# Token statistics from a row copy of the tokens, two load buffers for the first tile's spectra, gate products at two places

**Profile.** The page is one execution under the profiler, slowest core; times in us unless marked ns, Lnnn a source line. Parts: engine busy times, 40 slices in busy tenths (PEclk is TensorE's granted clock), DMA queues, the critical chain, the costliest instruction groups (busy, mean ns, idle before and its releaser), DMA issues.

```text
span 1266.2 us, 15074 instructions; the slowest of 8 cores (1240.3 to 1266.2 us)
## 1 busy us (share of the span) xinstructions
PE 1162.0 (92%) x5534; PEld 887.0 (70%) x5534; DVE 734.4 (58%) x1255; ACT 431.0 (34%) x794; POOL 362.9 (29%) x295
## 2 busy tenths in 40 slices
PE   5969999999996999989999899999999999998897
PEld 1336687888875788878777777777777777776443
DVE  5366549856763356656547456573656747565622
ACT  2245533423434533332232423323243332422100
POOL 1133310011002111100345353453444435443300
PEclk9978788889998999999999999999999999999877
DMA  9920021111011211010423323333242423318900
GB/s 274 322 71 1 1 67 50 34 55 55 31 44 46 80 42 38 25 35 1 143 93 96 104 88 117 100 104 99 94 124 96 116 84 101 119 50 234 272 1 33
DMA packets 56791, 112.00 MB, mean 88 GB/s; under 512 B 7432, under 2 KB 27338, under 8 KB 55566
## 3 DMA queue, kind: packets, MB, share of 16 engines
q1 hardware_dynamic: 47086, 84.65, 21.0%
q0 software_dynamic: 5120, 16.78, 4.6%
q10 hardware_dynamic: 4512, 9.60, 2.6%
HBM read 90.63 MB, written 20.39 MB: 88 GB/s over the span
## 4 chain that ended last, share of the span: by engine, by line
PE 59%; DVE 16%; issue 9%; POOL 5%; SPq 4%; DMA 4%; ACT 2%; DVEq 0%; ACTq 0%; POOLq 0%
PE pj L142 37%; PE quad L1686 4%; PE quad L525 4%; SPq L682 3%; PE pj L778 3%; POOL buffer L2032 2%; PE quad L812 2%; DMA buffer<-scratch_yh 2%; DVE buffer L1302 2%; DVE buffer L1927 2%; PE tr L2122 1%; PE tr L803 1%; PE quad L2136 1%; DVE buffer L1282 1%; PE tr L319 1%
## 5 line engine op out<-in xcount | busy, mean ns | idle before, releaser
L142 PE MATMUL pj<-buffer,buffer 128*128 128x512 f32 (+2 forms) x3216 | 727.0, 384 | 26.3 <-DVE buffer L1302 13.9
L142 PEld LDWEIGHTS pj<-buffer,buffer 128*128 128x128 f32 (+1 forms) x3216 | 568.6, 193 | 152.6 <-issue 16.3
L1900 DVE SCALAR_TENSOR_TENSOR buffer<-pj,buffer,buffer 128x504 f32<-128x504 f32 (+1 forms) x72 | 51.3, 712 | 188.8 <-ACT buffer L1794 188.7
L1794 ACT ACTIVATE buffer<-pj,buffer 128x512 f32<-128x512 f32 (+1 forms) x72 | 54.2, 752 | 276.2 <-PE pj L142 276.2
L743 POOL TENSOR_TENSOR buffer<-buffer,buffer 128x1024 fp32r<-128x1024 f32 x20 | 48.1, 2407 | 310.7 <-ACT buffer L1001 310.7
L2025 POOL TENSOR_TENSOR buffer<-buffer,buffer 128x1024 fp32r<-128x1024 f32 x31 | 73.7, 2378 | 131.7 <-ACT buffer L1779 131.5
L1171 DVE SCALAR_TENSOR_TENSOR buffer<-pj,buffer,buffer 128x504 f32<-128x504 f32 (+2 forms) x52 | 35.5, 683 | 117.9 <-ACT buffer L1015 117.5
L1015 ACT ACTIVATE buffer<-pj,buffer 128x512 f32<-128x512 f32 (+1 forms) x52 | 37.8, 727 | 194.2 <-PE pj L142 162.2
L525 PE MATMUL quad<-buffer,buffer 128*128 128x256 f32 (+1 forms) x320 | 73.4, 374 | 19.2 <-POOL buffer L575 19.2
L525 PEld LDWEIGHTS quad<-buffer,buffer 128*128 128x128 f32 x320 | 58.6, 197 | 38.4 <-issue 31.8
L2032 POOL DMA_INDIRECT buffer<-scratch_f_spec,buffer x64 | 63.9, 998 | 74.5 <-DVE buffer L1957 34.4
(11 more groups left out here) (197 smaller groups left out, 1419.3 us busy)
## 6 DMA issues: line engine op xcount, KB each, us to landing
buffer<-in_w_in SPq DMA_DIRECT2D x52, 512.0 KB, 3.7
scratch_f_spec<-buffer SPq DMA_DIRECT2D x64, 256.0 KB, 2.4
buffer<-in_x_t SPq DMA_DIRECT2D x4, 2048.0 KB, 29.2
buffer<-in_ada_w SPq DMA_DIRECT2D x4, 2048.0 KB, 26.5
buffer<-in_w_out ACTq DMA_DIRECT2D x8, 1024.0 KB, 17.1
buffer<-in_filt_w SPq DMA_DIRECT2D x33, 128.0 KB, 2.3
buffer<-in_ada_w SPq DMA_DIRECT2D x8, 512.0 KB, 4.8
buffer<-scratch_h_net SPq DMA_DIRECT2D x32, 128.0 KB, 2.5
```

What stands on the lines that cost most here:

```text
L142: ins = pe.matmul(out, w[:, a, k], x[b][:, k, at:at + width], start=(k == 0 and n == 0), stop=(k == KT - 1 and n == 2))
L1794: act.activation(conv_of(job), bank(job), ACT.Identity, bias=c[:, 3:4], scale=c[:, 1:2]).then_inc(S["cv_mid"], 1)
L1900: done(dve.scalar_tensor_tensor(a[:, :, 1:GRID_W], b[:, :, 0:GRID_W - 1], c[:, 0:1], a[:, :, 1:GRID_W], ALU.mult, ALU.add), "tap_mid")
```

**Starting point.**

| what | value |
|---|---|
| time, median of 3 runs | 1259.51 us (1253.77 to 1263.63) |
| the profiled execution's own time | 1267.95 us |
| its span on the slowest core, core 2 | 1266.2 us (all cores: 1240.3 to 1266.2) |
| TensorE busy | 1162.0 us, 92% |
| VectorE, ScalarE, GpSimd busy | 734.4, 431.0, 362.9 us |
| mean granted TensorE clock, cores 2 and 3 | 0.931 and 0.928 |
| the same, the other six cores | 0.960 to 0.966 |

**Task.**

```python
def rmsnorm(u, w):
    uf = u.astype(jnp.float32)
    uf = uf * lax.rsqrt(jnp.mean(uf * uf, axis=-1, keepdims=True) + EPS)
    return uf.astype(u.dtype) * w
...
shift_x, scale_x, gate_x = jnp.split(s_lat @ ada_w[l] + ada_b[l], 3, axis=-1)
p_x = (rmsnorm(x, norm_w[l]) * (1.0 + scale_x[:, None]) + shift_x[:, None]) @ w_in[l]
p_c = (rmsnorm(hc, norm_w[l]) * (1.0 + scale_c) + shift_c) @ w_in[l]
y_sc, hf_c, hb_c = ssd_mixer(p_c[..., COL_XBC:COL_DT], p_c[..., COL_DT:COL_ZH], seq_conv, *ssd_p, h0, h0)
y_sx, _, _ = ssd_mixer(p_x[..., COL_XBC:COL_DT], p_x[..., COL_DT:COL_ZH], grid_row_conv, *ssd_p, hf_c, hb_c)
y_hx = hyena_mixer(p_x[..., COL_HY:], grid_row_conv, *hy_p)
x = x + gate_x[:, None] * (merge_groups(p_x, y_sx, y_hx, gnorm_w[l]) @ w_out[l])
return rmsnorm(x, final_norm_w)
```

**Patch.**

**Statistics.** Each token block of 128 is loaded a second time as rows (128 tokens by 1024 channels, 512 KB; 18 such loads, into two buffers `tokens_row` in turn). ScalarE squares a row block and sums along the row into `roots` in one instruction; GpSimd adds EPS and raises to -0.5. The squares by channel block, GpSimd's adds, TensorE's square sums and VectorE's mean are gone. SyncE's `load_row(n)` waits until block n - 2 has been squared. The next quarter's spread stands inside `project_dt`, ahead of its last two blocks.

**Order of loads and of two VectorE steps.** The small constants are issued ahead of all tokens, and `dk` and `ones` are made behind the quarters.

**Spectra of tile 0.** Two load buffers in turn; `first_fwd` has its own place, which a finished scratch region leaves free (hence the wait on `st_mm`). On ScalarE the exponentials of batch b + 1 stand ahead of the copies of batch b, here and in the other tiles; on GpSimd folds 0 to 2 stand ahead of `split(13)`.

**Gate products.** The two of an iteration stand at two places: one ahead of the own outputs' work, one behind `keep_states`.

The diff, cut to its core:

```diff
@@ constants
-SQUARES_AT = [REST_AT + TOK + n for n in (7744, 8256, 8768, 9280, 9792, 12064)]
+FIRST_FWD_AT = REST_AT + TOK + 9376
+SQUARES_AT = [REST_AT + TOK + 7744 + n * D for n in range(2)]
@@ class Opening
+    def load_row(self, sp, n):
+        after(sp, self.S["sq_done"], n - 1)
+        sp.dma_start(self.tokens_row[n % 2], self.t["x_rows"][n] if n < CTX_AT else self.t["ctx_rows"][n - CTX_AT]).then_inc(self.row_in[n % 2], 16)
...
-        sp.dma_start(self.tokens(0), t["x_t"][0]).then_inc(self.keep["x_in"][0], 16)
+        self.load_row(sp, 0)
+        self.load_row(sp, 1)
         for n in range(KT // 2):
+            if n == 1:
+                self.load_row(sp, 2)
+                self.load_row(sp, 3)
             sp.dma_start(self.ada[:, 2 * n:2 * n + 2], t["ada_w"][2 * n:2 * n + 2, :, 0:2 * D].rearrange("k p n -> p k n")).then_inc(self.ada_in[n], 16)
...
-        for k in range(2, 5):
-            modulation(k)
-        pe.wait_ge(S["prep"], 2)
-        self.square_sums(pe, 0)
-        for k in range(5, KT):
+        for k in range(2, KT):
             modulation(k)
...
-    def square(self, act, q, k):
...
-        act.activation(out[:, 0:self.width(q)], self.tokens(q)[:, k], ACT.Square, scale=D ** -0.5).then_inc(self.S["sq_done"], 1)
+    def square(self, act, n):
+        act.wait_ge(self.row_in[n % 2], 16 * (n // 2 + 1))
+        row = self.tokens_row[n % 2]
+        act.activation(row, row, ACT.Square, scale=D ** -0.5, accum_out=self.keep["roots"][:, n:n + 1]).then_inc(self.S["sq_done"], 1)
...
-    def add_squares(self, pool, q):
...
-    def mean(self, dve, q):
...
     def powers(self, pool, q):
...
+        pool.wait_ge(self.S["sq_done"], self.chunks(q)[-1] + 1)
+        pool.tensor_scalar(out, out, EPS, None, ALU.add).then_inc(self.S["mean_done"], 1)
         pool.wait_ge(self.S["mean_done"], n)
@@ class Spectra
     def buffer(self, ct, b):
-        return self.number(ct, b) % 2 if ct else 0
+        return self.number(ct, b) % 2
...
@@ ssd, SyncE
-        for q in FIRST[1:]:
-            load_x(q)
         for dst, src in ((tri, t["k_tri"][:, 0:2]), (strict, t["k_tri"][:, 2:4]), (taps, t["ssd_taps"]), (dk, t["d_skip"]),
                          (bias, t["dt_bias"][0].partition_broadcast(P)), (a_neg, t["a_log"][0].partition_broadcast(P))):
             sp.dma_start(dst, src).then_inc(S["consts"], 16)
+        load_x(0)
+        for q in FIRST[1:]:
+            rows = O.chunks(q)
+            for n in rows[0:2]:
+                O.load_row(sp, n)
+            load_x(q)
+            for n in rows[2:]:
+                O.load_row(sp, n)
...
+                sp.wait_ge(S["st_mm"], 5 * 3 + 3)
                 spectra.load_table(sp)
@@ ssd, TensorE
-            project_dt(q, (lambda: O.square_sums(pe, FIRST[n + 1])) if 0 < n < QUARTERS else None)
-            if n == 0:
-                O.square_sums(pe, FIRST[1])
-            if n < QUARTERS:
-                O.spread(pe, FIRST[n + 1])
+            project_dt(q, (lambda: O.spread(pe, FIRST[n + 1])) if n < QUARTERS else None)
@@ ssd, ScalarE
-                squares = 2 * (k - KT // 2) if q == 0 else 2 * k
-                if q < QUARTERS and 0 <= squares < KT:
-                    for m in range(2):
-                        O.square(act, after_it, squares + m)
+                if k < len(rows):
+                    O.square(act, rows[k])
...
             if early:
                 spectra.window(act, 0, 0)
+                spectra.window(act, 0, 1)
                 spectra.keep_parts(act, 0, 0, st)
-                spectra.window(act, 0, 1)
...
@@ ssd, VectorE
-        dve.wait_ge(S["consts"], 16 * 6)
-        done(dve.tensor_tensor(dk[:, 0], dk[:, 0], dk[:, 1], ALU.add), "v_step")
-        done(dve.memset(ones, 1.0), "v_step")
...
+            if n == 1:
+                dve.wait_ge(S["consts"], 16 * 6)
             if n:
                 convolve((0, FIRST[n - 1]))
         convolve((0, FIRST[-1]))
+        done(dve.tensor_tensor(dk[:, 0], dk[:, 0], dk[:, 1], ALU.add), "v_step")
+        done(dve.memset(ones, 1.0), "v_step")
...
             if k == 1:
                 softplus_in()
+            if k < GATE_AT:
+                gate_product(2 * k - 2)
             if early:
...
                 keep_states(tail)
+            if k < GATE_AT:
+                gate_product(2 * k - 1)
             if more:
                 convolve((k, 1))
...
-            if k < GATE_AT:
-                gate_product(2 * k - 2)
-                gate_product(2 * k - 1)
@@ hyena, ScalarE
                 if tail:
+                    spectra.window(act, ct, 1)
                     keep_spectrum(ct, 0)
-                    spectra.window(act, ct, 1)
```

101 lines of the change are left out of this document (37 added, 64 removed).

**Effect.** Change in run time: -3.1%.

| | before | after |
|---|---|---|
| time, median of 4 runs each | 1256.64 us | 1213.82 us (1211.95 to 1229.04) |
| ratio, 95% interval | | 0.9689 (0.9588 to 0.9791) |
| profiled execution, and its span | 1267.95 and 1266.2 us | 1214.98 and 1213.2 us |
| the same kernel again, in a later set of runs | | ratio 0.9659 (0.9605 to 0.9713) |

The forecast was 1223 us, a ratio of 1223 / 1259.51 = 0.971, with a range of 1207 to 1244. First the page of the kernel after: span and busy time.

The account below looks back on a forecast made before the run. TensorE, busy 92% of the span, bounds the kernel from about 165 us; before, VectorE's late start and serial quarter chains. Gains 8.4 + 14.9 + 8.2 + 5 = 36.5 us give 1223 us, range 1207 to 1244.

Parts of the forecast that it names:

- The start: Opening until VectorE's first token step: starts at 59.9 instead of 68.30 us, a gain of 8.4 us, bounds 5.4 to 10.4.
- the layers' gain: Later filter layers at the start: without GpSimd's adds their 6.44 us should fall to 4.30; 0 to 2 us, not counted.
- The quarters: Quarters 0 to 2 of the token work: 14.7, 16.2 and 16.2 us, a gain of 14.9 us, bounds 0 to 20.
- ScalarE waits 1.3: Each quarter's row loads, landing 3.7 us after issue: ScalarE waits 1.3 us for the third block, none for the fourth.
- the spread: Spread of the roots on TensorE in each quarter: 1.5 us, right after GpSimd's steps, six step-size matmuls at 0.28 us following.
- The first rival: Quarters give nothing back: refills queue behind token loads, TensorE stays at its lower clock, loop 20 us; 1238 us, chance 0.20.
- The spectra: First tile's spectra: fold ahead of split removes the second transform's 7.67 us wait and 1.86 us slowness; net gain 8.2 us.
- The 1.3 us charged for the third fold: First tile's spectra: third fold comes late behind other ScalarE work, a loss of 1.3 us (0 to 3).
- The gate products: Two products per iteration, set apart where VectorE mostly idles: gain 5 us, bounds 0 to 7.2 from TensorE's waits.
- Later tiles: Exponentials ahead of copies in the later tiles: cost and gain nothing; bounds a gain of 3.3, a loss of 2 us.
- Lower clock for long: Rival over much of the run: a denser opening prolongs the 0.81 clock, costing 54 us; 1278 us, chance 0.05.
- the signs named ahead: First token step about 60 us, quarters 15 to 16, ScalarE idle about 1.3, output matmuls' waits below 2 together.

Follow-up runs that it names:

- `b_consts`: Kernel before, with only the small constants issued ahead of later token loads and VectorE's two small steps moved behind the quarters: first token step at 66.1 us, 2.3 earlier.
- `pool_adds`: Kernel after, plus eight GpSimd additions of 128x512 on unused data during the filter layers: first token step at 63.2 us, 6 us later.
- `x_ahead`: Kernel after, with all token loads issued ahead of row block 6: ratio to the kernel before 0.9792, quarters 0 to 2 of 31.4, 17.1 and 18.2 us.
- `rows4`: Kernel after, with four row buffers in place of two, loads in the same order: ratio to the kernel before 0.9658, quarters 0 to 2 of 16.6, 14.3, 14.3 us.
- `fold0`: Kernel after, with GpSimd's order in iteration 6 as before (fold 0, split, folds 1 to 4): that iteration takes 60.5 to 61.3 us.
- `win0`: Kernel after, with ScalarE's copies ahead of the exponentials again in the first tile's spectra: iteration 6 takes 51.2 to 51.6 us, against 52.8.
- `gate_together`: Kernel after, with both gate products of an iteration behind the third convolution again: iteration 4 takes 40.9 us against 38.3; 6 us in all.

**Why the prediction was right, and where it was wrong.**

**The sum.** 36.5 us forecast; 37.3 in the stages that the forecast counted on (11.2 + 10.0 + 9.3 + 6.8). That they agree is luck: the quarters gave 4.9 and the spectra 1.4 less than forecast, the start and the iterations 2.8 and 4.3 more, both above their stated bounds. The median time fell by 42.8 us, of which 4.6 lie behind iteration 6, where no edit explains them.

**The start** was mis-sized: the step that set aside the layers' gain ("I do not count that (0 to 2 us)"). The terms on core 0 against core 2 of the kernel before are the square sums' 3.66, the rows' pace 12.16 - 10.38 = 1.78, the constants' 3.1 (68.30 - 65.20, of which `b_consts` showed 2.3), and 33.98 - 31.00 = 2.98 for the layers: 11.5 us. The fourth is the one left out; 2.1 of it are steps that stood beside GpSimd's additions, which `pool_adds` shows to stretch them, and the other 0.8 no run separates.

**The quarters** failed at two steps. The first is rows C and D: "ScalarE waits 1.3", then "no wait". The waits came to 2.50, 2.46 and 2.95 us on core 0, which is 1.2, 1.2 and 1.7 more; quarters 0 to 2 came 1.2, 1.1 and 2.2 us above the forecast's 14.7, 16.2 and 16.2. The queue was not empty: on core 0 quarter 2's tokens, issued at 67.51, landed 11.9 us later, and row C of quarter 1 went out at 76.71. `x_ahead` shows that this is the smaller part (0.3 to 0.6 us); the refill itself, 4.1 us, and the fourth square, which then waits as well, are the larger. `rows4`, which takes the waits away, goes to 14.3, below the 14.9 that the forecast leaves without its 1.3. The second is the spread, which the loop runs as soon as GpSimd is done, with six matmuls at 0.28 us left behind it. On TensorE it stands behind the matmuls ahead of it too, and these wait for the copies behind the third square: the spread started 2.5 to 2.6 us after the roots were done, the last six matmuls ahead of it at 0.47 us each. The first rival, refills behind token loads and TensorE at the low level, priced 3.8 us on a quarter; both parts occurred in part, and came to 1 to 2 us.

**The spectra** were right in their mechanism (`fold0`) and in the 1.89 us of the second transform. The 1.3 us charged for the third fold was too small by 1.4, and `win0` shows what was not priced: VectorE's combine, behind the copies that the exponentials hold up.

**The gate products** were right in place: 5 us forecast, 6 by `gate_together`. The bound of 7.2 was too low, as it was read on core 2 alone; on core 0, at nearly the full clock, the same waits were 9.7 us, and fell by 5.9. The other 3 us of the 9.3 stay open.

**Later tiles:** no gain and no loss that the runs can tell, as forecast. **Lower clock for long:** it did not come; the granted clocks of the profiled execution are 0.964 to 0.977. Of the signs named ahead, the first token step came earlier (57.2 against about 60), two of three quarters were longer than 15 to 16 us, ScalarE waited more than 1.3 us, and the waits of the output and step-size matmuls together stayed above 2 us, since that of the step-size sums (L856) grew to 2.9.

**What to carry to other kernels.**

When a wait is put on an in-order engine, follow every instruction behind it to the engine that waits for that one, not only the chain that the wait is on: here waits of 2.5 and 3.0 us for a row cost quarters 1 and 2 3.0 and 4.1 us, with the copies queued behind them, the step-size matmuls behind those and the spread behind these, at a granted clock of 0.90 and 0.85 in place of 1.00. A statistic from a second copy of the data trades engine work for transfers; count the bytes per stage against what the queue moves (here 4 MB per quarter at 300 GB/s, near 14 us), and let the order of the loads and the number of buffers be decided by that. Order on one engine is judged by what the other engines can do meanwhile: exponentials ahead of copies looked free on ScalarE and cost 1.2 to 1.6 us through VectorE.

**What the hardware showed that was not expected.**

While GpSimd's additions of 128x512 ran back to back, on data that nothing uses, VectorE finished about one step per addition, whatever the step: one-input steps went from 0.35 to 1.42 us, a two-input step from 0.54 to 1.62, each about 1.07 us more, beside additions that started 1.35 us apart. The kernel before shows the same: its two additions in the second layer took 1.67 and 1.58 us, and the two steps of L392 beside them 1.62 us each. The Trainium skill (GPSIMD Engine Reference, Specifications) says that GpSimd shares its SBUF interfaces with VectorE and contends with VectorE's steps that have two SBUF inputs or run in a two-port mode; the two-input steps agree. The one-input steps lost as much; whether they ran in a two-port mode no row shows.

GpSimd's first computing instruction was slow in the kernel after, 4.15 us (L410) where the same step later took 0.23, and in `pool_adds`, 4.18 against 1.27. In the kernel before it was not: its first addition (L419) took 1.67 us and the next 1.58. No run shows what makes the difference. It was hidden in the kernel after, as the first root is needed only at 51 us.
